# Host-side layout of weights and inputs: blocks as loaded, transposed rows, transposed stores

**Trace summary.** One profiled execution on the slowest core, in us unless ns is written; L12 is line 12 of the kernel. 1 busy time (PEld: TensorE's weight loads), 2 busy tenths in 40 slices (PEclk: granted clock), 3 DMA queues, 4 the chain that ended last, 5 costly groups with the idle time before them and its releaser, 6 DMA issues.

```text
span 3437.4 us, 67612 instructions; the slowest of 8 cores (3393.5 to 3437.4 us)
## 1 busy us (share of the span) xinstructions
PE 3170.6 (92%) x21030; PEld 1941.5 (56%) x21030; DVE 2358.6 (69%) x4500; ACT 1411.2 (41%) x2569; POOL 530.1 (15%) x639
## 2 busy tenths in 40 slices
PE   6687778899999999999999999999999999999997
PEld 3243333556657475665657475656656475656664
DVE  3424456678777767778787777778776777778775
ACT  2154232344444434444444434444444444444432
POOL 3202111112111111112111111102111111102010
PEclk8678889899999999999999999999999999999999
DMA  9948997877868686877778696878778696877667
GB/s 188 183 105 179 209 190 194 271 227 253 252 218 282 206 280 209 271 232 251 248 229 278 209 290 208 277 230 262 238 235 273 197 289 213 266 232 258 231 212 232
DMA packets 288342, 799.70 MB, mean 233 GB/s; under 512 B 43823, under 2 KB 85935, under 8 KB 287998
## 3 DMA queue, kind: packets, MB, share of 16 engines
q1 hardware_dynamic: 224222, 742.82, 66.9%
q0 software_dynamic: 63776, 52.57, 11.6%
HBM read 769.97 MB, written 77.87 MB: 247 GB/s over the span
## 4 chain that ended last, share of the span: by engine, by line
PE 78%; DMA 8%; DVE 5%; issue 5%; ACT 3%; POOL 1%; SPq 1%; DVEq 0%; ACTq 0%; POOLq 0%
PE bank L1231 26%; PE bank L1273 14%; PE bank L976 12%; PE bank L1110 6%; PE bank L1150 6%; PE bank L1002 6%; DMA fring<-w_up 2%; PE bank L880 2%; PE bank L961 2%; DMA mring<-w_in 2%; PE bank L1191 1%; PE bank L1163 1%; DVE snap L1289 1%; DVE stv L1345 1%; DVE xres L1448 1%
## 5 line engine op out<-in xcount | busy, mean ns | idle before, releaser
L1231 PE MATMUL bank<-x2T,fring 128*128 128x256 f16 x5280 | 665.0, 275 | 21.2 <-ACT snap L1623 13.4
L1623 ACT ACTIVATE snap<-bank 128x512 f32<-128x512 f32 x668 | 396.6, 597 | 688.7 <-PE bank L1231 631.3
L1231 PEld LDWEIGHTS bank<-x2T,fring 128*128 128x128 f16 x5280 | 517.6, 99 | 129.4 <-issue 35.5
L976 PE MATMUL bank<-xT,mring 128*128 128x512 bf16 x2048 | 500.7, 391 | 30.2 <-ACT vb L1667 20.3
L1231 PE MATMUL bank<-Tb,fring 128*128 128x256 f16 x3960 | 503.8, 273 | 9.5 <-DVE snap L1289 8.1
L1289 DVE TENSOR_TENSOR snap<-bank,snap 128x512 f32<-128x512 f32 x495 | 338.9, 688 | 223.1 <-ACT snap L1623 121.3
L1273 PE MATMUL bank<-fring,hT 128*128 128x512 f16 x1980 | 459.7, 379 | 0.0
L1231 PEld LDWEIGHTS bank<-Tb,fring 128*128 128x128 f16 x3960 | 384.2, 98 | 95.0 <-issue 19.0
L1300 DVE SCALAR_TENSOR_TENSOR xres<-xres,bank 128x512 f32<-128x512 f32 x384 | 256.7, 683 | 200.8 <-PE bank L1150 140.1
L1935 POOL TENSOR_TENSOR mvl<-mvl,mhalf 128x1 f32<-128x1 f32 (+1 forms) x195 | 219.4, 1127 | 1101.1 <-DVE mvl L1434 1100.8
L976 PEld LDWEIGHTS bank<-xT,mring 128*128 128x128 bf16 x2048 | 200.5, 100 | 238.4 <-issue 56.2
(11 more groups left out here) (189 smaller groups left out, 3229.2 us busy)
## 6 DMA issues: line engine op xcount, KB each, us to landing
fring<-wscG SPq DMA_DIRECT2D x570, 512.0 KB, 6.7
mring<-wscM SPq DMA_DIRECT2D x330, 512.0 KB, 5.8
fring<-wscD SPq DMA_DIRECT2D x210, 512.0 KB, 4.8
fring<-wscD SPq DMA_DIRECT2D x105, 384.0 KB, 4.1
xres<-x_prompt SPq DMA_DIRECT2D x64, 512.0 KB, 9.8
y_prompt<-xres SPq DMA_DIRECT2D x64, 512.0 KB, 6.3
wscG<-snap SPq DMA_DIRECT2D x77, 256.0 KB, 10.7
wscM<-mring SPq DMA_DIRECT2D x22, 512.0 KB, 7.9
```

Of the source, the lines that this page charges most:

```text
L976: r = e.matmul(b[:, 0:Tn], lhsT=w[:, k * 256 + off:k * 256 + off + 128], rhs=rowsT(u)[:, k, 0:Tn], start=(k == 0), stop=(k == 7))
L1231: r = e.matmul(b[:, mat * 256:(mat + 1) * 256], lhsT=w[:, k * 256 + mat * 128:k * 256 + (mat + 1) * 128], rhs=x[:, k, :], start=(fresh and ...
L1623: e.activation(out=out, in_=in_, func=AF.Copy, scale=scale).then_inc(*s.up(*key))
```

**Old kernel.**

| what | value |
|---|---|
| time, median of 3 runs | 3433.42 us (3412.13 to 3435.45) |
| profiled execution: span of the slowest core | 3437.4 us |
| spans of the 8 cores | 3393.5 to 3437.4 us |
| PE busy | 3170.6 us (92%), 21030 matmuls |
| DVE / ACT / POOL busy | 2358.6 / 1411.2 / 530.1 us |
| DMA | 288342 packets, 799.70 MB, mean 233 GB/s |
| chain that ended last | PE 78%, DMA 8%, DVE 5%, issue 5%, ACT 3% |

**Computes.**

```python
z = x @ w_in                              # u | v | B | C | x_in, 512 columns each
v = layernorm_per_head(v)
a = u * (w_s_masked @ v + b_s)            # blocks of 128 positions, 4 heads
b = B * causal_conv3(C * x_in)
x = layernorm(ALPHA * x + concat(a, b) @ w_out)
q = x @ w_q                               # 4 heads of 256
o = softmax(q @ mem_k.T / 16) @ mem_v     # 256 memory rows
x = layernorm(ALPHA * x + o @ w_mem_o)
x = layernorm(ALPHA * x + (silu(x @ w_gate) * (x @ w_up)) @ w_down)
# prompt: mem_k = mem_prompt @ w_mem_k, mem_v = mem_prompt @ w_mem_v (also outputs)
# sample: mem_k and mem_v come from a cache
```

**Patch.** The host passes every weight as blocks of 128 partitions in the order in which they lie in the on-chip buffer, so each block is one contiguous transfer; x is passed a second time, transposed (`x_prompt_t`), as are the memory rows, the sample's cached keys, the sample rows and the small constants. The stages that turned these (`xt`, `mt`, `kts`, `kt` and three parts of `const`) are gone. The next tile's x is loaded straight into `xT` by two transfers after the last scores. Prompt keys and values are computed with dimensions on the partitions and stored transposed; the host turns them back. The gate and up blocks arrive in quarters, of which three are stored from the ring itself instead of from copies by ScalarE, and sums alternate between two halves of `form`. The scheduler takes 14 us for the landing of `xT` and 4 us for other transfers, as before.

```diff
-    w_in = din("w_in", [D, 2560])
-    w_gate = din("w_gate", [D, DFF])
-    w_up = din("w_up", [D, DFF])
-    w_down = din("w_down", [DFF, D])
+    xpt = din("x_prompt_t", [NT, 2, 128, 2048])
+    w_open = din("w_open", [len(PIECES[:14] + MEMORY), 128, 2048])
+    w_gu = din("w_gate_up", [11, 128, 4096])
+    w_down = din("w_down", [11, 128, 2048])
...
     for s in range(4):
-        out.append((("xt", u, s), 0.0))
-        if s:
-            out += [(("v", u, s - 1), 0.0), (("vn", u, s - 1), DELAY["vn"])]
-    return out + [(("v", u, 3), 0.0), (("vn", u, 3), DELAY["vn"])]
+        out += [(("v", u, s), 0.0), (("vn", u, s), DELAY["vn"])]
+    return out
...
+def landing(name):
+    return 14.0 if name[:4] == "d_xt" else 4.0 if name[:2] == "d_" else 0.0
...
-                elif kind == "xt":
-                    e.wait_ge(*d_r[4 if u == S else stg[2]].at(u, stg[2]))
-                    turn8(pool, key, xrow(u, stg[2]), SP, identb, ps, BF16)
                 elif kind == "v":
                     for k in range(8):
+                        if u != S and k % 4 == 0:
+                            e.wait_ge(*d_xt[k // 4].at(u))
...
-                        r = e.matmul(b[:], lhsT=memT[:, k, mc * 128:(mc + 1) * 128], rhs=p[:, (k % 4) * 512:(k % 4 + 1) * 512],
-                                     start=(k == 0), stop=(k == 7))
+                            r = e.matmul(b[:, dd * 256:(dd + 1) * 256], lhsT=p[:, (k % 4) * 512 + d * 128:(k % 4) * 512 + (d + 1) * 128],
+                                         rhs=memT[:, k, :], start=(dd == 0 and k == 0), stop=(k == 7), skip_group_check=True)
...
-                    for i, h, F in ((1, 0, 0), (2, 1, 0), (4, 1, 1)):
-                        copy(form[:, PLACE[i] * 1024:(PLACE[i] + 1) * 1024].rearrange("p (k a n) -> p k a n", k=4, a=2),
-                             g[:, h * 4:(h + 1) * 4, :, F * 128:(F + 1) * 128], s_form, "g", c, i)
+                    for i in (1, 2, 4):
+                        e.dma_start(out=wscG[q // 2][:, (q % 2) * 1024:(q % 2 + 1) * 1024], in_=quarter(c, i)).then_inc(*d_pg[c % 3].up("g", c, i))
...
-                    e.dma_start(out=t.rearrange("p (k n) -> p k n", n=512), in_=krows(w, k * 512, 4, c0, 512)).then_inc(*s.up(n))
+                e.dma_start(out=mslot(n), in_=w_open[n]).then_inc(*d_mo[n % RM].up(n))
...
-                for mat, w in enumerate((w_gate, w_up)):
-                    e.dma_start(out=gslot(c)[:, :, mat, :], in_=krows(w, 0, 8, c * 256, 256)).then_inc(*d_fo[c % 3].up("gu", c, *(() if mat else (0,))))
+                e.dma_start(out=fring[:, ((c + 2) % 3) * 4096:((c + 2) % 3 + 1) * 4096], in_=w_gu[c]).then_inc(*d_fo[c % 3].up("gu", c))
...
-                            e.dma_start(out=xrow(v, s), in_=xp[v * 512 + s * 128:v * 512 + (s + 1) * 128, :]).then_inc(*d_r[s].up(v, s))
+                elif kind == "sc" and stg[2:] == (1, 3) and u + 1 < NT:
+                    e.wait_ge(*mps.at(u, "sc", 1, 3))
+                    for h in range(2):
+                        e.dma_start(out=xT[:, h * 4:(h + 1) * 4, :].rearrange("p k t -> p (k t)"), in_=xpt[u + 1, h]).then_inc(*d_xt[h].up(u + 1))
```

More of the change, by code:

```diff
@@ L214, in stages_val @@
         out += [(("g", u, 0, s), 0.0), (("st", u, "ln2", s, 0), DELAY["st"])]
-    rows = [(("xt", v, 0), 0.0), (("xt", v, 1), 0.0)]
+    rows = []
     for s in range(2):
@@ L326, in plan @@
     for item, events in journal.awaits.items():
-        makers[item] = [(journal.source[e], e[0][:2] == "d_") for e in events if e in journal.source and journal.source[e][1] != item[1] or item[1] != ("const",) and e in journal.source and journal.source[e] != item]
+        makers[item] = [(journal.source[e], landing(e[0])) for e in events if e in journal.source and journal.source[e][1] != item[1] or item[1] != ("const",) and e in journal.source and journal.source[e] != item]
     done = {}
@@ L535, in gslot, with quarter, summed @@
         def gslot(c):
-            return fring[:, ((c + 2) % 3) * 4096:((c + 2) % 3 + 1) * 4096].rearrange("p (k a n) -> p k a n", k=8, a=2)
+            return fring[:, ((c + 2) % 3) * 4096:((c + 2) % 3 + 1) * 4096].rearrange("p (q k a n) -> p q k a n", q=4, k=4, a=2)
+        def quarter(c, i):
+            j = {1: 0, 2: 2, 4: 3}[i]
+            return fring[:, ((c + 2) % 3) * 4096 + j * 1024:((c + 2) % 3) * 4096 + (j + 1) * 1024]
+        def summed(c, i, n):
+            o = (c % 2) * 4096 + FSLOT[i] * 1024
+            return form[:, o:o + n]
         DORDER = (6, 2, 3, 4, 5, 0, 1)
@@ L565, in program @@
         d_y = [sig("d_y%d" % i, 16) for i in range(9)]
-        d_r = [sig("d_r%d" % i, 16) for i in range(5)]
+        d_xt = [sig("d_xt%d" % i, 16) for i in range(2)]
+        d_xts = sig("d_xts", 16)
+        d_ck = [sig("d_ck%d" % i, 16) for i in range(2)]
+        d_mem = sig("d_mem", 16)
         d_c = [sig("d_c%d" % i, 16) for i in range(6)]
         d_ln = [sig("d_ln%d" % i, 16) for i in range(3)]
-        d_row = [sig("d_row%d" % i, 16) for i in range(2)]
         d_kvo = [sig("d_kvo%d" % i, 16) for i in range(2)]
         d_wmo, d_vs = sig("d_wmo", 16), sig("d_vs", 16)
-        d_form = [sig("d_form%d" % i, 16) for i in range(7)]
+        d_form = {i: [sig("d_form%d_%d" % (i, p), 16) for p in range(2)] for i in (5, 6, 7, 3)}
+        d_pg = [sig("d_pg%d" % i, 16) for i in range(3)]
         d_sumd = {i: [sig("d_sum%d_%d" % (i, p), 16) for p in range(2)] for i in (5, 6, 7, 4)}
@@ L642, in piece, with formed, formed_down, kept @@
             return (t - 1) * 60 + k
+        def formed(e):
+            for j in (5, 6, 7, 3):
+                e.wait_ge(*d_form[j][0].at("g", 10))
+                e.wait_ge(*d_form[j][1].at("g", 9))
+        def formed_down(e):
+            for j in (5, 6, 7, 4):
+                e.wait_ge(*d_sumd[j][1].at(9))
+                e.wait_ge(*d_sumd[j][0].at(10))
+        def kept(e):
+            for c in (8, 9, 10):
+                e.wait_ge(*d_pg[c % 3].at("g", c, 4))
         def fsource(k):
@@ L1005, in tensor_program @@
                 elif kind == "x1t":
+                    if u in (0, S):
+                        e.wait_ge(*s_dc.at("identb"))
                     e.wait_ge(*s_x16.at(u, "ln1", stg[2]))
@@ L1010, in tensor_program @@
                     turn8(pool, key, x16[xi(u, "ln2", stg[2]) % 2][0:SP, :].bitcast(FP16), SP, identh, ps, FP16)
-                elif kind == "mt":
-                    e.wait_ge(*d_row[stg[2]].at("mem", stg[2]))
-                    turn8(BM, key, mrow[stg[2]], 128, identb, mps, BF16)
                 elif kind == "kv":
-                    w, n, mc = stg[2:]
-                    if n == 0 and w == 0:
-                        e.wait_ge(*s_copy.at(0, "mt", mc))
+                    w, n, dp = stg[2:]
+                    if n == 0 and w == 0 and dp == 0:
+                        e.wait_ge(*d_mem.at())
                     b = BM.take(*key)
[L1019 to L1024, removed]
-                        r = e.matmul(b[:], lhsT=memT[:, k, mc * 128:(mc + 1) * 128], rhs=p[:, (k % 4) * 512:(k % 4 + 1) * 512],
-                                     start=(k == 0), stop=(k == 7))
+                    for dd in range(2):
+                        d = dp * 2 + dd
+                        for k in range(8):
+                            name = "m%s%d%d" % ("kv"[w], n, k // 4)
+                            have(0, name)
+                            if dd == 0 and k == 0:
+                                room(BM, *key)
+                            p = mslot(mi(0, name))
+                            r = e.matmul(b[:, dd * 256:(dd + 1) * 256], lhsT=p[:, (k % 4) * 512 + d * 128:(k % 4) * 512 + (d + 1) * 128],
+                                         rhs=memT[:, k, :], start=(dd == 0 and k == 0), stop=(k == 7), skip_group_check=True)
                     r.then_inc(*mps.up(*key))
[L1028 to L1031, removed]
                 elif kind == "q":
@@ L1162, in tensor_program @@
                     for k in range(8):
-                        r = e.matmul(b[:], lhsT=gslot(c)[:, k, mat, F * 128:(F + 1) * 128], rhs=x2T[:, k, :], start=(k == 0), stop=(k == 7))
+                        r = e.matmul(b[:], lhsT=gslot(c)[:, (k // 4) * 2 + F, k % 4, mat, :], rhs=x2T[:, k, :], start=(k == 0), stop=(k == 7))
                     r.then_inc(*fps.up(*key))
@@ L1486, in vector_program @@
                     g = gslot(c)
-                    def quarter(h, F):
-                        return g[:, h * 4:(h + 1) * 4, :, F * 128:(F + 1) * 128]
-                    def made(i):
-                        return form[:, PLACE[i] * 1024:(PLACE[i] + 1) * 1024].rearrange("p (k a n) -> p k a n", k=4, a=2)
+                    b11, b12, b21, b22 = [g[:, j].rearrange("p k a n -> p (k a n)") for j in range(4)]
                     e.wait_ge(*d_fo[c % 3].at("gu", c))
                     for i in (5, 6, 7, 3):
-                        if c:
-                            e.wait_ge(*d_form[PLACE[i]].at("g", c - 1))
-                        elif i == 5:
```

(108 more changed lines are left out.)

226 lines of the change are left out of this document (68 added, 158 removed).

**Outcome.** The kernel now needs 1.4% more time.

| what | before | after |
|---|---|---|
| time, median of the timed runs | 3433.42 us | 3477.79 us |
| ratio, undisturbed runs of each | | 1.014 (95% interval 1.0104 to 1.0177) |
| span of the slowest core, profiled execution | 3437.4 us | 3470.2 us |
| first score matmul of tile 2, mean of 8 cores | 710.4 us | 689.4 us |
| one tile after that, mean of 13 tiles and 8 cores | 192.7 us | 198.1 us |

What follows compares the result with a forecast made beforehand. The prediction held the opening bound by DMA transfers (0.92 busy) and the fifteen tiles by PE. 3433 - 70 - 22 = 3341 us, lowered to 3335 for shorter load, sum and store chains; range 3280 to 3385 us, faster 0.91.

Steps and rivals of the forecast that it cites:

- 70 us less in the opening: Opening, about the first 600 us: of 82 us less DMA time, 70 us counted, with PE's 451 us the next floor.
- 22 us less in the tiles: Fifteen tiles: turning x holds PE 1.77 us per tile, 27 us; some turns fill waits, so 22 us counted.
- The way to slower that was named: Tiles: x loads behind weight loads land in 30 us, not 14; PE stands 135 us, about 3475 us; slower 0.03.
- The saving of DMA time: Opening, GpSimd's queue: longer packets raise 124 to about 167 GB/s, 315 to 233 us, 82 us less.
- forecast to stay at 234 us: Opening: DMA time of the queue other than GpSimd's, claimed unchanged at 234 us.

**Why the prediction was wrong.**

**The outcome and its cause.** 3335 us and "faster" were forecast, and the kernel took 3478 us, 1.4% more than before. The forecast was 70 us less in the opening (all that comes ahead of the scores of tile 2) and 22 us less in the tiles; measured were 12 to 21 us less in the opening and 70 us more in the tiles. The main cause is the order of the stages in the tile loop. The scheduler made a new one when the stages that turn x were taken out, and with it one tile takes 198.1 instead of 192.7 us. With the old order written out and all else of the change kept, the tile takes 192.5 us and the kernel 3402.5 us, 0.991 of the kernel before; with the new order written into the unchanged kernel its tile takes 200.5 us and the kernel 1.029 of before.

**How the order costs.** PE's idle time per tile rose from 5.5 to 12.0 us, and with the old order it is 6.9 us. In the new order VectorE works 3.2 us of FFN sums (two adds and two statistics, 2.5 us, and a gate sum of 0.7 us) inside the norm of a tile's last 128 rows, and ScalarE works a gate activation with its table load (1.28 and 0.63 us) ahead of the copies that the next stage needs. PE, in the tile that was looked at, then waits 4.2 us for the rows (2.1 before) and 3.1 us for v (1.35 before); in ten tiles these waits grow from 34.9 to 82.7 us. All this is where a tile's second norm ends and its FFN begins, and PE's own order has gate products ahead of the last turn there, which before stood behind it. The Trainium skill (TensorE: Matmul & The Clock Gate, "Architectural detail: the array is 16× 32×32, not 1× 128×128") has the queues of ScalarE and VectorE as strictly first in, first out. The trace agrees: ScalarE's copy at 1162.72 us starts only behind the gate activation of 1162.19 us, while PE waits. How much each of these changes costs was not isolated: with VectorE's sums or ScalarE's activation moved back, or both, the wait aimed at shrinks (48.7 to 8.5 us, 34.0 to 16.0 us), but PE waits elsewhere instead and is idle for 11.3 to 12.9 us a tile, read at a granted clock of 0.95 to 0.96 against 0.98.

**The step that failed: the turns' price taken off the tile.** The prediction took the 1.77 us per tile that PE spends on turning x, let some of it be filler, and counted 22 us in fifteen tiles. It read the price rightly (1.7 us measured) and had no term for what else moves: it held the order of all other work fixed although the scheduler that makes it stood beside the change. And even with the order held the term was too large: PE's idle time per tile rose from 5.5 to 6.9 us, so that 0.2 us a tile are left, 3 us in all and not 22. Of the 1.7 us of turns, 1.4 us had filled waits of PE.

**The way to slower that was named.** It was a late landing of x, with PE idle for 9 us a tile. That did not happen: the loads landed within 13.8 us, about as forecast, and before they were needed. That the time named for it, 3475 us, is close to the 3478 us measured is chance: the mechanism was another.

**The opening.** The saving of DMA time was right: 315 to 245 us on GpSimd's queue, 70 us of 82 forecast; SyncE's queue, forecast to stay at 234 us, took 249 us. The step that failed is the next: that 70 us of it lie on the path. The opening became 21 us shorter as a mean of the 8 cores, and 12 us on the six that were not late before the change. 17 us (16 on the six) are gained before the first scores (214.3 to 197.3 us); from there to the scores of tile 2 it is 496.1 us before and 492.1 us after, and on the six 488.8 and 492.6 us: nothing was gained there, although DMA went from 0.86 to 0.79 busy in 200 to 700 us (core 5). PE is busy for 424 of these 500 us before and 418 after, so the opening was not at PE's floor either. The waits look like a chain of load, sum, store and refill whose links wait for each other, but no run shows it. Putting ScalarE's copies back, so that a ring slot need not wait for its stores (119 us of such waits), moved the wait to the sums (90 us), and the scores of tile 2 came no earlier, 697.6 against 693.6 us; that kernel has one buffer of sums instead of two, so it does not price the wait for the stores alone. What sets the opening's length is left open.

**What to carry to other kernels.**

Where a scheduler orders the work, taking out a stage is a change to every engine's order: compare the orders of before and after around the tightest point of the loop ahead of pricing anything, and keep the old order as a candidate; here that is worth 75 us, 3477.8 to 3402.5 us, while two single pieces of the order put back left PE as idle as it was. Work taken off the busiest engine counts only where that engine does not wait right after it: here 0.2 of 1.7 us a tile; look at what stands next to the removed rows in its timeline. And DMA engines that are over 0.9 busy in a stage are not proof that the stage shrinks with their work: look for what the transfers and the buffers wait for. Before a mean over cores is compared, look at the cores one by one: two late ones made a gain of 12 us look like 21.

**What the hardware showed that was not expected.**

Casting transfers gained little from packets six times as long: GpSimd's queue went from 124 to 159 GB/s, counted as written, as its packets in the first 600 us went from 0.69 to 4.4 KB on average (38.93 MB in 56288 and in 8928 packets). The table load took 1.28 us. The activation ahead of it ended at 1160.88 us, 0.01 us before it began, and the one behind it started at 1162.19 us, 0.02 us after its end at 1162.17 us. The Trainium skill (ScalarE: Activation LUTs, "What ACT_TABLE_LOAD costs") gives about 1283 ns for the load, which agrees, and about 1380 ns of drain with it, of which no gap is seen here.
